# Mean square of x1 in six own subs: six of eight chunks squared and summed on GpSimd, three products instead of eight

### What does this kernel compute?

```python
def rmsnorm(x, g):
    xf = x.astype(jnp.float32)
    y = xf * lax.rsqrt(jnp.mean(xf * xf, axis=-1, keepdims=True) + RMS_EPS)
    return (y * g.astype(jnp.float32)).astype(x.dtype)
...
        xp = xp + merge_groups(y_lru, y_att, out_norm_lru[l], out_norm_attn[l], w_out[l])
        xp = xp + swiglu(rmsnorm(xp, norm_ffn[l]), w_gate[l], w_up[l], w_down[l])
```

### Which lines change?

In subs 9 to 14 chunks 0 to 5 of x1 are squared on GpSimd in f32 and added up there; the sum is rounded to bf16 and enters the PSUM sum as one product, in the place where chunk 5 had its own. Chunks 6 and 7 stay as they were. In subs 9 and 10 (m < 12) GpSimd's six chunks come in one run, in subs 11 to 14 in pairs ahead of each K copy. The tiles of the sums lie in memory that the squares of chunks 0 to 3 had. Subs 8 and 15 are untouched.

```diff
--- before.py
+++ after.py
@@ -276,6 +276,8 @@
         sum_x = [view(mem_q, 12288 + 2048 * i, [128, SUB]) for i in range(2)]
         sum_xb = view(mem_q, 14336, [128, SUB], BF16)
         sqm = view(mem_t, 0, [128, 8, SUB], BF16)
+        sum_1 = [view(mem_t, 2048 * i, [128, SUB]) for i in range(2)]
+        sum_1b = sqm[:, 4, :]
         s_sg = view(mem_w, 0, [128, NFF * 16])
         f_x2q = view(mem_w, 2048, [128, 8, 16], BF16)
         f_r2 = view(mem_w, 2304, [128, 16])
@@ -848,7 +850,16 @@
                 m = pe.matmul(bank(b), lhsT=w_out_bf[:, kc, d * 128:(d + 1) * 128], rhs=y, start=(kc == 0), stop=(kc == 7))
             m.then_inc(*pe_mix.on(n, "out", d))
 
+        def summed(n):
+            return 8 < n < LAST
+
         def pe_x1s(pe, n, d):
+            if summed(n) and d < 5:
+                return
+            if summed(n) and d == 5:
+                pe.wait_ge(*pool_mix.at(n, "x1 sum"))
+                pe.matmul(bank(7), lhsT=ones_d[:], rhs=sum_1b, start=True, stop=False, skip_group_check=True)
+                return
             pe.wait_ge(*act_mix.at(n, "x1q", d))
             m = pe.matmul(bank(7), lhsT=ones_d[:], rhs=sqm[:, d, :], start=(d == 0), stop=(d == 7), skip_group_check=True)
             if d == 7:
@@ -1315,6 +1326,8 @@
             act.wait_ge(*act_mix.at(n, "ya ln"))
             act.activation(out=ra, in_=ra, func=AF.Exp, scale=-0.5).then_inc(*act_mix.on(n, "ya"))
             for d in range(8):
+                if summed(n) and d < 6:
+                    continue
                 act.wait_ge(*dve_mix.at(n, "x1", d))
                 act.activation(out=sqm[:, d, :], in_=x1_of(n)[:, d, :], func=AF.Square).then_inc(*act_mix.on(n, "x1q", d))
                 if n == 8 and d % 2:
@@ -1973,18 +1986,40 @@
             row = (n - 4) * SUB + j * 128
             pool.dma_start(out=Vscr[row:row + 128, :], in_=V1[:, (4 * n + j) % 5, :]).then_inc(*v_out[j].on(n))
 
+        def pool_x1(pool, n, d):
+            if not summed(n):
+                return
+            pool.wait_ge(*dve_mix.at(n, "x1", d))
+            if d == 0:
+                pool.wait_ge(*dve_gates.at(n, "ylru", 3))
+            elif d > 1:
+                pool.wait_ge(*pool_mix.at(n, "x1 add", d - 1))
+            pool.tensor_tensor(out=sum_1[d > 0], in0=x1[:, d, :], in1=x1[:, d, :], op=ALU.mult).then_inc(*pool_mix.on(n, "x1 sq", d))
+            if d > 0:
+                pool.wait_ge(*pool_mix.at(n, "x1 sq", d))
+                pool.tensor_tensor(out=sum_1[0], in0=sum_1[0], in1=sum_1[1], op=ALU.add).then_inc(*pool_mix.on(n, "x1 add", d))
+            if d == 5:
+                pool.wait_ge(*pool_mix.at(n, "x1 add", 5))
+                pool.tensor_scalar(out=sum_1b, in0=sum_1[0], scalar1=1.0, scalar2=1.0, op0=ALU.mult, op1=ALU.mult).then_inc(*pool_mix.on(n, "x1 sum"))
+
         def pool_AC(pool, n):
             if n == LAST:
                 return
             m = n + 1
             for c in range(4):
                 pool_tap(pool, m, c)
+            if m < 12:
+                for d in range(6):
+                    pool_x1(pool, n, d)
             if n == 8:
                 for i in range(16, 22):
                     pool.wait_ge(*(pe_proj.at(9, "u", 2 * (i - 16)) if i < 18 else pe_mix.at(8, "out", i - 18)))
                     pool_ffn_piece(pool, i)
             if m >= 12:
                 for j in range(4):
+                    if j < 3:
+                        pool_x1(pool, n, 2 * j)
+                        pool_x1(pool, n, 2 * j + 1)
                     pool.wait_ge(*dve_proj.at(m, "k", j))
                     pool.tensor_scalar(out=Kr[:, j, m % 5, :], in0=kst[j % 2], scalar1=1.0, scalar2=1.0, op0=ALU.mult, op1=ALU.mult).then_inc(*pool_proj.on(m, "k", j))
                     pool.dma_start(out=o_kwin[m - 12, j], in_=kst[j % 2]).then_inc(*kf_out[j % 2].on(m, j))
```

### Where does the old version spend its time?

How to read it: one execution, slowest core, us unless ns; L and a number is a source line. 1 busy time by engine, 2 the same in 40 slices (tenths; PEclk the granted TensorE clock), 3 DMA queues, 4 the chain that set the end, 5 groups by cost and what they waited for, 6 DMA issues and landing times.

```text
span 2052.9 us, 36167 instructions; the slowest of 8 cores (2029.5 to 2052.9 us)
## 1 busy us (share of the span) xinstructions
PE 1795.5 (87%) x11560; PEld 877.6 (43%) x11777; DVE 1081.4 (53%) x1541; ACT 889.7 (43%) x1252; POOL 602.2 (29%) x635
## 2 busy tenths in 40 slices
PE   5466768775999999999999999999999999988997
PEld 1132333442445444544554455445544554444443
DVE  3885775552446644653465347534753575355213
ACT  4675554732255225532543254325432543264111
POOL 4774641222333131323123312331343122011000
PEclk8678888998999999999999999999999999999998
DMA  7694576627686563355337534663466346532444
GB/s 164 136 229 107 109 134 180 124 52 159 180 180 165 195 180 115 114 196 180 112 117 231 181 109 119 231 182 107 124 231 180 107 119 217 159 87 73 145 134 145
DMA packets 150054, 308.35 MB, mean 150 GB/s; under 512 B 20160, under 2 KB 23104, under 8 KB 149520
## 3 DMA queue, kind: packets, MB, share of 16 engines
q1 hardware_dynamic: 133568, 258.84, 41.5%
q0 software_dynamic: 16304, 47.20, 12.6%
HBM read 293.47 MB, written 57.32 MB: 171 GB/s over the span
## 4 chain that ended last, share of the span: by engine, by line
PE 67%; DVE 13%; issue 7%; DMA 6%; ACT 4%; POOL 2%; DVEq 1%; ACTq 0%; SPq 0%; POOLq 0%
PE psum L937 27%; PE psum L798 11%; PE psum L700 10%; PE psum L848 5%; DVE mem_w L1504 3%; PE psum L774 3%; PE psum L697 2%; PE psum L744 2%; DMA mem_kv<-ckT 2%; DMA mem_g<-xs 1%; DMA mem_r<-xs 1%; DVE mem_w L1526 1%; DVE mem_o L1504 1%; DVE mem_g L1661 1%; DVE mem_q L1772 1%
## 5 line engine op out<-in xcount | busy, mean ns | idle before, releaser
L937 PE MATMUL psum<-mem_g,mem_r 128*128 128x512 bf16 x2753 | 619.6, 379 | 10.1 <-DVE mem_g L1680 7.5
L937 PEld LDWEIGHTS psum<-mem_g,mem_r 128*128 128x128 bf16 x2816 | 274.5, 98 | 340.8 <-issue 8.9
L798 PE MATMUL psum<-mem_g,mem_r 128*128 128x512 bf16 x1323 | 326.6, 379 | 21.3 <-DVE mem_g L1661 12.0
L1756 DVE TENSOR_TENSOR mem_g<-mem_q,psum 128x512 bf16<-128x512 f32 x176 | 120.8, 686 | 424.2 <-PE psum L937 336.9
L1340 ACT ACTIVATE mem_q<-psum 128x512 f32<-128x512 f32 x176 | 105.1, 597 | 464.9 <-PE psum L937 386.5
L1398 ACT ACTIVATE mem_g<-psum 128x1024 bf16<-128x1024 f32 x224 | 226.9, 1019 | 120.3 <-PE psum L744 110.6
L2056 POOL TENSOR_TENSOR mem_m<-mem_g 128x512 bf16<-128x512 f32 x56 | 73.0, 1304 | 475.0 <-DVE mem_g L1661 467.1
L700 PE MATMUL psum<-xn,mem_r 128*128 128x512 bf16 x797 | 186.6, 379 | 6.5 <-ACT mem_x L1217 5.6
L798 PEld LDWEIGHTS psum<-mem_g,mem_r 128*128 128x128 bf16 x1408 | 123.7, 97 | 155.9 <-issue 20.7
L848 PE MATMUL psum<-mem_q,mem_o 128*128 128x512 bf16 x498 | 121.0, 385 | 27.9 <-DVE mem_g L1675 17.1
L1504 DVE SCALAR_TENSOR_TENSOR mem_w<-mem_m,par,mem_w 128x512 f32<-128x512 f32 x144 | 130.9, 910 | 19.8 <-POOL mem_w L1897 9.7
(11 more groups left out here) (258 smaller groups left out, 2551.4 us busy)
## 6 DMA issues: line engine op xcount, KB each, us to landing
mem_r<-wf_s SPq DMA_DIRECT2D x506, 256.0 KB, 2.7
mem_r<-wi_s SPq DMA_DIRECT2D x130, 256.0 KB, 3.0
mem_r<-xs SPq DMA_DIRECT2D x38, 512.0 KB, 11.3
mem_g<-xs SPq DMA_DIRECT2D x56, 256.0 KB, 4.8
mem_x<-xs SPq DMA_DIRECT2D x26, 512.0 KB, 5.0
o_y<-mem_g SPq DMA_DIRECT2D x48, 256.0 KB, 3.6
wf_s<-w_ffn POOLq DMA_DIRECT2D x22, 512.0 KB, 13.5
mem_kv<-Vscr SPq DMA_DIRECT2D x12, 768.0 KB, 4.8
```

The lines of the kernel that those rows point to most:

```text
L798: m = pe.matmul(bank(dbank(n, d)), lhsT=ring[:, slot_of(n, k), j, :], rhs=hmid[:, f, :], start=(f == 0), stop=(f == NFF - 1))
L937: m = pe.matmul(bank(gu_bank(n, f, w)), lhsT=ring[:, slot_of(n, k), kc, :], rhs=xn2[:, kc, :], start=(kc == 0), stop=(kc == 7))
L1756: dve.tensor_tensor(out=hmid[:, f, :], in0=sg[f % 2], in1=bank(gu_bank(n, f, "u")), op=ALU.mult).then_inc(*dve_ffn.on(n, "h", f))
```

### How long did it take before?

| quantity | value |
|---|---|
| time, median of 3 runs | 2056.04 us (2053.95 to 2226.35) |
| the profiled execution | 2054.49 us |
| its span (slowest core; all eight 2029.5 to 2052.9) | 2052.9 us |
| TensorE busy | 1795.5 us, 87% |
| VectorE busy | 1081.4 us, 53% |
| ScalarE busy | 889.7 us, 43% |
| GpSimd busy | 602.2 us, 29% |
| share of the chain that ended last | TensorE 67%, VectorE 13%, GpSimd 2% |

### What did the forecast say?

TensorE was taken to bind. A gain of 2.2 us in the first two subs and a loss of 1.6 us in the last four summed to -0.6 us, giving 2055.5 us, range 2050 to 2066 us.

### Did it help?

Change in run time: +0.78%.

| kernel | median, us | ratio to the kernel before | 95% interval |
|---|---|---|---|
| before | 2057.12 (6 runs) | 1 | |
| the change | 2072.7 (6 runs, 2067.5 to 2077.16) | 1.0078 | 1.0057 to 1.0098 |

A forecast was written before the change was run, and what follows sets the result against it.

The forecast's parts named there:

- What binds: In the subs with the new norm, TensorE binds: busy 22.89 of 23.00 us at a granted clock of 1.00.
- ScalarE's six dropped squares: On ScalarE, which waits 3.04 us for chunk 5 of x1, dropping squares of 0.63 us gives nothing.
- What is saved: On TensorE, five 128x512 products of 0.22 us fewer per sub: 1.1 us, or 6.6 us over six subs.
- The first two subs: In subs 9 and 10, GpSimd keeps up with the chunks and the 1.1 us are kept: -2.2 us.
- The chain on GpSimd: In the last four subs, squares, adds, K copies and DMA issues take 16.0 us from chunk 1.
- The price of a wait: In the last four subs, TensorE waits about 1.5 us, losing 0.4 us each after the saving: +1.6 us.
- The strongest way to slower: GpSimd at recorded maxima beside busy VectorE: last four subs lose 4.5 us each, first two 1.4; +21 us, 2077 us.

### Why was the prediction wrong?

The prediction was 2055.5 us with a range of 2050 to 2066, no change that matters. The kernel takes 2072.7 us for 2057.12, ratio 1.0078 [1.0057, 1.0098]. Main cause: in the last four of the six subs GpSimd's sum of squares comes 2.8 us after TensorE is ready for it, and in 24 of 32 such waits (eight cores, four subs) TensorE's granted clock falls to 0.50 behind the wait. With the one product moved behind the next group of eight in all six subs, and nothing else altered, the wait in the last four is 1.1 us, the clock stays at 1.00, and the kernel takes 2058.9 us, ratio 1.0001 [0.9986, 1.0016].

- **What binds.** That TensorE binds there, and that ScalarE's six dropped squares give nothing, held: ScalarE is busy for 22.6 us less and nothing came of it.
- **What is saved.** Five products of 0.22 us, 1.1 us for a sub, held: with the product moved behind the next group of eight, where in the first two subs it waits for nothing, sub 10 takes 201.42 us for 202.50.
- **The first two subs.** That GpSimd keeps up and the 1.1 us are kept was wrong: TensorE waits 0.71 us, and the first product of the V group, the eight products that come next, starts 0.55 to 0.59 us after the late one, for 0.21 us before. These subs take 0.1 and 0.2 us more than before, where 2.2 us less in sum was forecast. On core 0 in sub 10 the chain from chunk 1's square to the sum takes 15.1 us, 13.6 of durations and 1.5 of gaps between them; a chunk costs GpSimd 2.9 us, gaps included, and comes every 2.6 us, now that the products in between are gone, for the 2.45 and 2.75 us of the forecast. Without the gaps the sum would have been in time.
- **The chain on GpSimd.** That the chain is too slow beside the K copies of the last four subs was foretold, but its term was mis-sized: 16.0 us from chunk 1 to the sum, which measured 17.2 us. The squares and adds take 1.05 and 1.40 us in the median on core 0, but each starts some 0.15 us after the one it waits for has ended, eight times in the chain. In sub 12 on core 0 the durations alone come to 16.1 us, near the 16.0 in part by luck (the squares and adds are longer than forecast by 0.4 us, the K copies and issues shorter by 0.3); the eight gaps, 1.2 us, are the term that was left out. The wait became 2.8 us for the 1.5 forecast. (The Trainium skill, "GPSIMD Engine Reference", section 3.1, has GpSimd's two-input add about twice as slow as VectorE's; the trace agrees, with 1.40 us beside 0.69 for VectorE's residual add of the same size, which takes one input from PSUM.)
- **The price of a wait.** The step that failed outright is that a wait costs its own length, at a clock taken as 1.00 throughout. On core 0 in sub 12, behind the wait of 2.78 us, the next eight products took 3.39 us for 1.89, at a clock of 0.50. With eight products whose result nothing uses put into the wait, which cut it to 1.1 us and left the sum as late as it was, the six subs took 1227.0 us for 1232.1: the clock is 5.1 us of the 14.5 us that these subs lost. The other 9.4 us are the late sum itself, less what the dropped products saved. Waits (2.8 us) and the slower start of the V group behind them (0.35 us) less the saving (1.1 us) make 2.05 us for each of four subs, 8.2 us; about 1 us, most of it in sub 12, stays unexplained. Set against the forecast of -0.6 us for the six subs, the miss of 15.1 us is made of 5.1 us of clock, 5.1 us of longer waits in the last four subs, 1.4 us of waits in the first two, 2.1 us of slower starts of the V group, and 1.4 us that are open.
- **The range.** The strongest way to slower, 4.5 us in each of the last four subs, was nearly reached: they lost 3.2 to 4.0 us. It was tied to every GpSimd instruction at its slowest, while GpSimd near its usual pace, the gaps and the clock bring nearly as much.

The K copies are what makes the last four subs differ, as far as the traces tell: with none in the chain TensorE waits 0.7 us, with two 2.8 us, and the rest of the chain has the same work. No run took them out of the chain. Summing four chunks for six, with one K copy in the chain, made the wait 1.5 us and the time 2061.77 us, ratio 1.0024 [1.0008, 1.004]: a shorter chain whose result is also due earlier is about as late. No arrangement that was tried beats the kernel before. Whether one in which the sum arrives in time everywhere would keep the full 6.6 us was not tried.

### What carries over to other kernels?

When work moves to an idle engine, compare the time at which its result arrives with the time at which the binding engine asks for it, chunk by chunk, with the hand-over gap between dependent instructions (here 0.15 us) and all other work in that engine's queue (here 1.0 us for a K copy). An engine that is 29% busy can still be late for one consumer. A wait of 2.8 us on TensorE cost about 1.3 us more where the clock fell behind it, and moving the consumer one group later took back the whole loss here.

### What did the runs show of the hardware that was not expected?

- After waits of 2.34 to 2.96 us in a stream that had run at a granted clock of 1.00, the clock fell to 0.50 in most cases (24 of 32, one of them behind a wait of only 2.34 us) and not in others of the same length (2.77 us on core 3 in sub 11: no fall); behind waits of up to 1.5 us it did not fall at this place in any of the runs.
- A wait left a further gap behind it, at full clock too, when the V group came next: its first product starts 0.59 us after the late one in sub 10 of the changed kernel, core 0, for 0.21 us in the kernel before. With the product moved, so that one of the same kind comes next, it was 0.21 us (1300.86 to 1301.07 on core 0), and with four chunks summed, where an output group comes next, 0.22 to 0.28 us. The V group has several semaphore waits of its own ahead of it; whether they are the cause was not tested.

```profile
899.75 0.38 PE L861 MATMUL psum<-mem_t,ones_d 128*128 128x512 bf16 x1 [0.71 <-POOL mem_t L2003]
900.34 1.89 PE L699 MATMUL psum<-mem_r,xn 128*128 128x512 bf16 x8 [0.21 <-issue]
902.06 0.59 PE L864 MATMUL psum<-mem_t,ones_d 128*128 128x512 bf16 x2
```

- On GpSimd an instruction that waits for the one just before it in the same queue starts about 0.15 us after its end (1297.60 to 1297.74 us), one that does not wait for it starts at once (an add ends at 1299.27, the K copy behind it starts at 1299.25).
